# Twelve own-row units with high and low rows as one stationary operand, and another order of work at V's end

### Which function is being tuned?

```python
u = _rmsnorm(hp, g_mix[i])                       # hp: 512 prompt rows, or one sample row
q, k, v, z, xbc, dt = _split_proj(u, w_in[i])    # 2048 -> 1024 each of q, k, v, z; xbc 1536; dt 16
o_attn = _attn_out(_prompt_diff_attn(q, k, v, lam), w_subln[i], lam_init)
xs, bm, cm, dtv, a = _ssm_inputs(_causal_conv(xpad, conv_w[i], conv_b[i]), dt, dt_bias[i], a_log[i])
y, st = _ssd_chunked(xs, dtv, a, bm, cm)
mix = jnp.concatenate([o_attn, _ssm_out(y, xs, d_skip[i], z, w_ssm_norm[i])], axis=-1)
h = hp + mix @ w_out
h = h + jnp.square(jax.nn.relu(rmsnorm(h, g_ffn) @ w_up)) @ w_down
h = h + rmsnorm(p_l @ w_ple, w_ple_norm) * jax.nn.sigmoid(h @ w_ple_gate)
```

### What was edited?

The twelve units Q4 to Q7 and Z0 to Z7 form three groups. For them the 64 high rows and the 64 low rows stand side by side as one stationary operand of 128 columns (`upk`, built once by GpSimd), so that one matmul multiplies both by the high weights; a second one multiplies the 64 high rows by the low weights. That makes eight matmuls a unit instead of twelve. The two halves of the result are added in the turn, by a stacked identity. The sample's row has no column left: ScalarE multiplies each quarter of the raw unit by the sample's 128 inputs (`tmp`), GpSimd adds the quarters up over a group (`acc`), and TensorE sums the partitions in the turn. VectorE overwrites the raw unit, so its subtraction waits for ScalarE's four products. The exponentials of the lambdas move from step 3 to step 7. At V's end the splits of the first embedding unit come behind the side work of that step, the high part of the gated rows behind both, the second part's groups begin with the other pair of banks, and TensorE multiplies the first embedding unit before it turns the last V rows.

```diff
+PACKED = [u for _, _, us in OWN_GROUPS[1:4] for u in us]
 # ScalarE, behind the high part of a unit (split_hi)
+                if UNITS[w] in PACKED:
+                    m = PACKED.index(UNITS[w])
+                    act.wait_ge(init, 2)
+                    for j in range(4):
+                        if m:
+                            act.wait_ge(s_add, 4 * m - 3 + j)
+                        k = 4 * (UNITS[w][1] % 4) + j
+                        A(tmp[j], raw[SLOT[w]][:, j * 512:(j + 1) * 512], ACT.Copy, scale=us[:, k:k + 1])\
+                            .then_inc(s_prod, 1)
 # VectorE, ahead of the low part (split_lo)
+                if UNITS[w] in PACKED:
+                    dve.wait_ge(s_prod, 4 * PACKED.index(UNITS[w]) + 4)
 # GpSimd, once
+            step(tt(us, xt[:, :, SEQ], gmix, ALU.mult))
+            step(pool.tensor_copy(upk[:, :, 0:OWN], uhl[:, :, 0, PREV:SEQ]))
+            pool.tensor_copy(upk[:, :, OWN:P], uhl[:, :, 1, PREV:SEQ]).then_inc(init, 1)
 # GpSimd, at the head of every step s: sample_sums(AHEAD[s] + {1: 3, 3: 1}.get(s, 0))
+                    for j in range(4):
+                        pool.wait_ge(s_prod, 4 * m + j + 1)
+                        if m % 4 == 0 and j == 0:
+                            pool.tensor_copy(a, tmp[j]).then_inc(s_add, 1)
+                        else:
+                            tt(a, a, tmp[j], ALU.add).then_inc(s_add, 1)
+                        pool.wait_ge(s_add, 4 * m + j + 1)
 # TensorE, own_unit
+                if u in PACKED:
+                    pe.wait_ge(init, 5)
+                    for lo in (False, True) if q < 3 else (True, False):
+                        m = OWN if lo else P
+                        pe.wait_ge(lo_done if lo else hi_done, pieces(w, 0))
+                        for i in range(4):
+                            last = mm(ps[0:m, 6], upk[:, 4 * q + i, 0:m], part_of(w, lo)[:, i * 512:(i + 1) * 512],
+                                      start=q == 0 and i == 0 and not lo, stop=q == 3 and i == 3 and not lo)
+                    last.then_inc(unit_done, 1)
+                    return
 # TensorE, the turn of a group
+                    if us[0] in PACKED:
+                        pe.wait_ge(s_add, 4 * PACKED.index(us[0]) + 16)
+                        for c in range(4):
+                            cols = slice(c * P, (c + 1) * P)
+                            mm(ps[:, 7, c * N:c * N + OWN], tok[g % 2][:, cols], T["sident"], start=True, stop=True)
+                            last = mm(ps[:, 7, c * N + OWN:(c + 1) * N], acc[(g - 1) % 2][:, cols], sel2, start=True,
+                                      stop=True)
 # ScalarE and VectorE, the loop over steps
-                if s <= S_TAIL and s != S_TWO:
+                if s <= S_TAIL and s not in (S_TWO - 1, S_TWO):
                     hi_upto(AHEAD[s] + {1: 3, 3: 1}.get(s, 0))
                 if s <= S_TAIL:
                     side(s)
+                if s == S_TWO - 1:
+                    hi_upto(AHEAD[s])
+                    mix_hi()
                 if s == 3:
                     small_work()
+                if s == 7:
+                    lambdas()
 # TensorE, the second part
-                        wait_read(pe, FULL[("V", 6)])
-                        wait_read(pe, FULL[("V", 7)])
+                        wait_read(pe, FULL[("V", 6 + g // 2)])
-                    last = owned_products(ps[OWNED, g % 4], ...
+                    last = owned_products(ps[OWNED, (g + 2) % 4], ...
             for s in range(S_TWO, STEPS + 3):
+                if s == S_TWO:
+                    second_part_unit(s)
                 if s <= S_TAIL:
                     side(s)
-                if s < STEPS:
+                if S_TWO < s < STEPS:
                     second_part_unit(s)
```

More of the change, by code:

```diff
@@ L228, in build @@
         wh = {i: at(f"wh{i}", [UNIT], slot_at[i], F32R) for i in sorted(set(HSLOT))}
+        tmp = [at(f"prod{j}", [512], r_x + KEPT + j * 2048) for j in range(4)]
+        upk = at("upk", [KT, P], slot_at[SPARE], F32R)
         r_own = r_u + (N_SLOTS - N_FIRST) * block_
@@ L254, in build @@
         dtf = at("dtf", [TU], r_pg)
+        acc = [at(f"smp_acc{i}", [512], r_pg + 2112 + i * 2048) for i in range(2)]
         states = at("states", [2, 512], r_pg)
@@ L332, in build @@
         ws = sb("ws", [PAGES, NH])
-        wn = sb("wn", [NH])
+        wn, us, sel2 = sb("wn", [NH]), sb("us", [KT]), sb("sel2", [2])
         lamp = at("lamp", [2, DK], r_pg + 12096)
@@ L369, in build @@
         u_hi, u_lo = sem("u_hi"), sem("u_lo")
+        s_prod, s_add = sem("sample_products_act"), sem("sample_sums_pool")
         lam_s, lam_e = sem("lam_sums"), sem("lam_exps")
@@ L420, in build @@
         DT_EX, DT_LN, S_SIG, DEC_READY = 2, 3, 4, 5
-        msk_in, m_sub, diag = sem("decay_terms"), sem("decay_differences"), sem("diagonals")
+        ssm_pool, m_sub = sem("ssm_operands_pool"), sem("decay_differences")
+        MSK_READY, XDD_POOL, DIAG_READY = 1, 3, 5
         m_args = sem("decay_args")
@@ L427, in build @@
         XDD_READY, WIN_READY, WDD_READY, MASK_READY = 1, 2, 3, 5
-        w_fac, xdd_pool = sem("ssm_factors"), sem("ssm_operands_pool")
+        w_fac = sem("ssm_factors")
         y_vec = sem("ssm_vector")
@@ L448, in wait_dead @@
         def wait_dead(eng, slot):
+            if slot == SPARE:
+                eng.wait_ge(unit_done, W[PACKED[-1]] + 1)
             if slot in DEAD_AT:
@@ L586, in small_work, with lambdas @@
                 A(phl[:, :, 0], pin, ACT.Copy).then_inc(small_hi, 1)
+            def lambdas():
                 act.wait_ge(lam_s, 2)
@@ L592, in side @@
                 kind, t = ORDER[s]
[L593 to L596, removed]
                 if kind in ("X", "B"):
@@ L608, in side @@
                     kd, _, us = OWN_GROUPS[g]
-                    rows, width = (NC_ - 3, 256) if kd == "C" else (OWN + 1, 512)
+                    rows, width = (NC_ - 3, 256) if kd == "C" else (P if us[0] in PACKED else OWN + 1, 512)
                     act.wait_ge(unit_done, W[us[-1]] + 1)
@@ L756, in side, with mix_hi @@
                     A(mix[:, tiles, 0], ot[:, tiles], ACT.Copy).then_inc(mixa_hi, 1)
+            def mix_hi():
+                act.wait_ge(z_vec, Z_N)
+                act.wait_ge(unit_done, W_V7 + 1)
+                A(mix[:, XT:KT, 0], yt, ACT.Copy).then_inc(mixs_hi, 1)
             for s in range(STEPS + 3):
-                if s <= S_TAIL and s != S_TWO:
+                if s <= S_TAIL and s not in (S_TWO - 1, S_TWO):
                     hi_upto(AHEAD[s] + {1: 3, 3: 1}.get(s, 0))
@@ L772, in _ @@
                     act.wait_ge(tok_zero, 2)
-                    A(tok[g % 2][OWNED], ps[OWNED, g % 4], ACT.Copy).then_inc(tok_cp, 1)
+                    A(tok[g % 2][OWNED], ps[OWNED, (g + 2) % 4], ACT.Copy).then_inc(tok_cp, 1)
                 for g in ENDED.get(s - 2, []):
@@ L901, in side @@
                 kind, t = ORDER[s]
-                if s == S_TWO - 1:
-                    dve.wait_ge(mixs_hi, 1)
-                    tt(mix[:, XT:, 1], yt, mix[:, XT:, 0].bitcast(F32), ALU.subtract).then_inc(mixs_lo, 1)
                 if kind in ("X", "B", "Klo", "Vlo"):
@@ L1164, in _ @@
                     side(s)
+                if s == S_TWO - 1:
+                    lo_upto(AHEAD[s])
+                    dve.wait_ge(mixs_hi, 1)
+                    tt(mix[:, XT:, 1], yt, mix[:, XT:, 0].bitcast(F32), ALU.subtract).then_inc(mixs_lo, 1)
                 if s == 3:
                     small_work()
+                if s == 7:
+                    lambdas()
                 if s == S_TWO:
@@ L1243, in _ @@
             pool.wait_ge(x_sum, 1)
+            pool.wait_ge(g_in, 16)
+            for c in range(len(X_CHUNKS)):
+                pool.wait_ge(x_in[c], 16)
+            pool.memset(sel2[:, 0:1], 1.0)
+            step(pool.memset(sel2[:, 1:2], 0.0))
+            step(tt(us, xt[:, :, SEQ], gmix, ALU.mult))
             step(pool.memset(xr[0][:, 0:3], 0.0))
@@ L1248, in _ @@
             pool.memset(xso, 0.0).then_inc(init, 1)
+            pool.wait_ge(u_hi, KT)
+            pool.wait_ge(u_lo, KT)
+            step(pool.tensor_copy(upk[:, :, 0:OWN], uhl[:, :, 0, PREV:SEQ]))
+            pool.tensor_copy(upk[:, :, OWN:P], uhl[:, :, 1, PREV:SEQ]).then_inc(init, 1)
             pool.wait_ge(pt_in, 16)
@@ L1255, in _, with sample_sums @@
             step(pool.tensor_copy(sconv[:, :, 0:3], V["state"].rearrange("p (t i) -> p t i", i=3)))
+            added = [0]
+            def sample_sums(n):
+                while added[0] < n:
+                    u = UNITS[added[0]]
+                    added[0] += 1
+                    if u not in PACKED:
+                        continue
+                    m = PACKED.index(u)
+                    a = acc[m // 4 % 2]
+                    if m == 0:
+                        pool.wait_ge(x_red, 5)
+                    if m == 8:
+                        pool.wait_ge(own_turned, 2)
```

(23 more changed lines are left out.)

### Where does the old version spend its time?

One profiled execution on the slowest core, in us unless ns is written; L12 is line 12 of the kernel. 1 busy time (PEld: TensorE's weight loads), 2 busy tenths in 40 slices (PEclk: granted clock), 3 DMA queues, 4 the chain that ended last, 5 costly groups with the idle time before them and its releaser, 6 DMA issues.

```text
span 953.3 us, 14597 instructions; the slowest of 8 cores (941.0 to 953.3 us)
## 1 busy us (share of the span) xinstructions
PE 904.7 (95%) x5317; PEld 665.6 (70%) x5317; DVE 697.4 (73%) x574; ACT 527.9 (55%) x516; POOL 119.2 (13%) x111
## 2 busy tenths in 40 slices
PE   4988999999999999997999999999999999999995
PEld 3977899899799999997655655655555455545553
DVE  3885655556558884576699999888877777777884
ACT  5654543434113133554767877777766666666683
POOL 0010011123226730353000030000000000000000
PEclk9999999999999999998899999999999999999998
DMA  8653553435346643549899999999999999999991
GB/s 259 215 193 133 200 198 134 177 105 97 89 171 206 227 136 115 221 185 326 275 318 344 344 340 329 349 341 333 338 343 347 323 345 345 341 332 345 349 359 42
DMA packets 42021, 242.30 MB, mean 254 GB/s; under 512 B 9184, under 2 KB 9696, under 8 KB 15584
## 3 DMA queue, kind: packets, MB, share of 16 engines
q1 hardware_dynamic: 31104, 220.46, 67.4%
q0 software_dynamic: 4608, 16.78, 5.4%
q10 hardware_dynamic: 6240, 4.13, 2.0%
HBM read 239.19 MB, written 2.17 MB: 253 GB/s over the span
## 4 chain that ended last, share of the span: by engine, by line
PE 62%; DMA 21%; DVE 6%; issue 5%; ACT 4%; POOL 1%; DVEq 0%; SPq 0%; ACTq 0%; POOLq 0%
PE ps L1371 26%; DMA raw<-in_w 20%; PE ps L1431 19%; PE ps L1435 10%; DVE wl L839 3%; ACT wh L538 2%; DMA page<-in_cache_v,pidx 2%; PE ps L1485 1%; PE ps L1724 1%; ACT page L730 1%; PE ps L1553 1%; DVE vsum L1118 1%; PE ps L1665 0%; PE ps L1679 0%; PE ps L1523 0%
## 5 line engine op out<-in xcount | busy, mean ns | idle before, releaser
L839 DVE TENSOR_TENSOR wl<-raw,wh 128x2048 fp32r<-128x2048 f32 (+1 forms) x209 | 477.2, 2293 | 103.3 <-ACT wh L538 101.4
L538 ACT ACTIVATE wh<-raw 128x2048 fp32r<-128x2048 f32 (+1 forms) x209 | 391.4, 1885 | 101.6 <-DMA raw<-in_w 94.3
L1371 PE MATMUL ps<-uhl,wh 128*128 128x258 f32 x1600 | 208.1, 292 | 17.0 <-ACT wh L538 16.4
L1371 PEld LDWEIGHTS ps<-uhl,wh 128*128 128x128 f32 x1600 | 202.2, 196 | 22.6 <-issue 21.8
L1431 PE MATMUL ps<-wh,u 128*65 128x512 f32 x640 | 161.7, 394 | 1.0 <-DVE u L1217 0.5
L1431 PEld LDWEIGHTS ps<-wh,u 128*65 128x65 f32 x640 | 84.6, 136 | 58.7 <-issue 2.8
L1371 PE MATMUL ps<-uhl,wl 128*128 128x258 f32 x800 | 101.1, 283 | 0.0
L1371 PEld LDWEIGHTS ps<-uhl,wl 128*128 128x128 f32 x800 | 97.7, 189 | 0.5 <-issue 0.5
L1431 PE MATMUL ps<-wh,hid 128*65 128x512 f32 x384 | 96.7, 394 | 1.0 <-ACT wh L538 1.0
L1435 PE MATMUL ps<-wl,u 128*65 128x512 f32 x320 | 87.5, 395 | 2.5 <-DVE wl L839 2.4
L1431 PEld LDWEIGHTS ps<-wh,hid 128*65 128x65 f32 x384 | 51.3, 135 | 39.5 <-issue 4.6
(11 more groups left out here) (312 smaller groups left out, 757.3 us busy)
## 6 DMA issues: line engine op xcount, KB each, us to landing
raw<-in_w SPq DMA_DIRECT2D x203, 1024.0 KB, 17.6
xt<-in_x SPq DMA_DIRECT2D x3, 1032.0 KB, 14.0
raw<-in_w SPq DMA_DIRECT2D x6, 512.0 KB, 13.1
xt<-in_x SPq DMA_DIRECT2D x2, 516.0 KB, 9.7
tab<-in_tables ACTq DMA_DIRECT2D x1, 651.0 KB, 7.9
ht<-in_x ACTq DMA_DIRECT2D x1, 528.0 KB, 5.7
st<-in_state ACTq DMA_DIRECT2D x1, 512.0 KB, 11.3
out_ssm_p<-xdd ACTq DMA_DIRECT2D x1, 512.0 KB, 2.6
```

Of the source, the lines that this page charges most:

```text
L538: A(wh[HSLOT[w]][:, part_], raw[SLOT[w]][:, part_], ACT.Copy).then_inc(hi_done, 1)
L839: tt(wl[SLOT[w]][:, part_], raw[SLOT[w]][:, part_], wh[HSLOT[w]][:, part_].bitcast(F32), ALU.subtract).then_inc(lo_done, 1)
L1371: last = mm(ps[:, bank_pair(f) + i, 0:TH], block_of(w, k, lo), uhl[:, k, part_, i * TH:(i + 1) * TH], start=k == 0 and not lo and part_ == ...
```

### How long did it take before?

| What | Before |
|---|---|
| time, median of 3 runs | 958.87 us (956.80 to 959.88) |
| profiled execution | 954.87 us, span of the slowest core 953.3 us |
| span of the eight cores | 941.0 to 953.3 us, mean granted TensorE clock 0.985 to 0.99 |
| TensorE busy | 904.7 us (95%); VectorE 697.4 (73%), ScalarE 527.9 (55%), GpSimd 119.2 (13%) |
| 60 to 185 us | TensorE busy 121.67 of 125 us, transfers 160 GB/s |
| 440 to 455 us | TensorE busy 9.11 of 15 us, granted clock 0.73 |
| 455 to 460, 460 to 465, 465 to 470 us | transfers 280, 246, 229 GB/s |
| 500 to 550 us | TensorE busy 49.46 of 50 us, transfers 345 GB/s |
| one split of a unit, mean | ScalarE (L538) 1907 ns, VectorE (L839) 2288 ns |
| one step of the convolution (L943) and its last product (L950), mean | 752 ns and 688 ns |

### What did the forecast say?

The prediction took TensorE to bound the stretch of the twelve Q and Z units. It summed 958.9 + 3 (that stretch) - 1.5 (lambdas) - 4.5 (V's end) = 956 us, range 946 to 966.

### Did it help?

Run time went up by 2.2%.

The changed kernel took 980.26 us (979.05 to 981.0, four runs) where the kernel before took 959.19 us beside it: ratio 1.0223, 95% interval 1.0204 to 1.0241. It was forecast at 956 us.

A forecast was written before the change was run, and what follows sets the result against it.

The forecast's parts named there:

- The saving on TensorE: Stretch of the twelve Q and Z units: eight matmuls fewer save about 1.9 us a pair, 11.3 us over six.
- The exclusion: Q and Z stretch: GpSimd's additions and VectorE's operations serialize, 18.9 us per period; whole gain lost and about 3 us more.
- the way to the other side: Between X units, additions and splits serialize: period 20 us, time about 964 us; slower by over 0.3% had chance 0.32.
- V's end: After the V units: TensorE starts the first embedding unit about 6 us sooner, weight transfers lose less; 4.5 us gained.
- The lambdas: Letting the exponentials of the lambdas wait frees ScalarE early; 1.5 us gained.

### Why was the prediction wrong?

The change cost 2.2% by two causes that the runs take apart. The larger one: GpSimd's additions and VectorE's operations on two SBUF tiles shut each other out, and the packed units, with the later lambdas, make the kernel 1.3% slower without the new order (967.11 us beside 955.31 us, ratio 1.0130). The smaller one: the new order at V's end makes a transfer late that the next additions need, and alone makes the kernel 1% slower (963.39 us, ratio 1.0096). A period below is one X unit with its two packed units, and V's end is the passage from the V units to the second part of the kernel. The forecast had 1.5 us of loss for the first part, lambdas included, where it measured 11.8 us, and 4.5 us of gain for the second, where it measured 8.1 us of loss; so the second was missed by more.

**The saving on TensorE.** Forecast: eight matmuls fewer per pair of packed units, 11.3 us in all. The matmuls did go, but over four periods TensorE was busy 73.85 us where it had been 73.43 us, as its granted clock fell from 0.98 to 0.90 of 2.4 GHz, and it idled 8.6 us besides. With GpSimd's additions cut to 8 of 512 columns the period was 17.6 us on average instead of 18.4 us, so even then less than half of the 1.9 us per period came through.

**The exclusion.** Forecast: additions and VectorE's operations follow each other, 18.9 us per period, and the stretch loses its whole gain and 3 us more. The mechanism was right and the size was not: the period became 20.6 us and the loss 12 us. The step that failed is that sum. It had 9 us for GpSimd's additions, from about eight of 1.2 us each (which make 9.6 us). In the trace an undisturbed addition takes 1.3 us, and the 30 additions and two copies (0.61 us each) of four periods make 10 us per period. With VectorE's 9.8 us that is 19.8 us, and the two periods in which ScalarE loads no table took 20.3 and 19.6 us. The other two took 21.1 and 21.5 us: in each a table load of 1.28 us stands ahead of a product on ScalarE, GpSimd waits 1.7 and 1.4 us for that product, and neither engine has an addition, a split or a convolution step to do then. The sum had nothing for such waits; that the loads make these two periods longer is read from the trace and not tried alone. The forecast named periods of 20 us as the way to the other side, and gave it too little weight.

That it is the additions is shown: with them cut to 8 of 512 columns, the rows of x in the weights' queue both times, the kernel took 950.9 us instead of 967.4 us, with every product of ScalarE in place. Taking away ScalarE's wait for the additions gained nothing: with eight tiles for its products instead of four the loss stayed at 1.2%, but there ScalarE waited 4.5 to 5.0 us in three of four periods for a small copy that stood behind the additions on GpSimd, so what the wait alone costs stays open. That the engines exclude each other is read from the traces: an addition of 8 columns took 0.20 us alone and 2.31 us beside a split of 2.29 us. A run in which equally long additions spared VectorE was not made, so how much of these 16.5 us is the exclusion, and how much the additions' own time in the chain, is not shown.

The Trainium skill, page "SBUF — State Buffer", section "SBUF: two separate sides", says that VectorE and GpSimd share one pair of ports as an exclusive lock, held for a whole instruction, and that a VectorE operation with two SBUF inputs takes it against a GpSimd operation that reads SBUF. This trace agrees: a subtraction of 2.29 us took 3.13 us behind an addition, and the next addition 3.09 us behind the subtraction instead of 1.3 us.

**V's end.** Forecast: TensorE starts sooner, the weights lose less, 4.5 us gained. This step failed in its sign. On core 4 before, TensorE paused ahead of V's last turn (busy 9.11 of 15 us from 440 to 455 us), then the transfers fell to 252 GB/s from 455 to 470 us, and the core's own rows of x were issued at 460.2 us and landed 5.7 us later. The forecast counted the low rate only as a loss. On all cores before, the rows came 5.7 to 11.7 us after their issue, and on core 1, where they took 11.2 us, 410 packets of the weights passed meanwhile. After the change 2,357 of them passed on core 1, the rows came 58.5 us after their issue, and VectorE waited 19.6 us for them. That the pause is what left the transfers free is read from the traces; that the order makes the rows late, and that their lateness is its whole loss, is shown. With the order alone they came 32.9 to 57.8 us after their issue. With this transfer put into the weights' queue, the changed kernel lost 1.3% and not 2.2%; and the new order without packed units, with the transfer so moved, was faster than the kernel before, ratio 0.997 (0.9954 to 0.9985). That is about 3 us, where 4.5 us had been forecast for the order.

**The lambdas.** Forecast: 1.5 us gained, from ScalarE being free early; no row was named for it. It was not tried alone, and the trace shows no gain: from 20 to 200 us ScalarE loads a table three times before (at 60.75, 71.66 and 81.68 us on core 4) and three times after (at 60.86, 105.53 and 125.91 us on core 1), and the last two now come with GpSimd's waits of 1.7 and 1.4 us. What the move cost or gained stays open.

### What carries over to other kernels?

Before work goes to an idle GpSimd, add up what VectorE does there on two SBUF tiles: the two share the time. Take the price of an instruction from a row of its own kind, and look what else on the chain, such as a table load, leaves both without work. Before a pause is taken out of a stream, look which small transfers on other queues land in it; put them into the stream's own queue, ahead of their use, or issue them much earlier.

### What did the runs show of the hardware?

A transfer in pieces of 264 bytes on one queue, beside a queue of large weight packets that took 83.7% of the transfer engines' time, took 58.5 us; in that time its queue passed 2,208 packets and the other 2,357. With 100 packets of the weights beside it the same transfer took 5.7 us, and in line on the weights' own queue 6.1 to 9.4 us. The Trainium skill, page "DMA: Bandwidth & Descriptors", section "Queues, rings and completion order", says that each engine takes turns between the queues it has work for, a packet at a time. The near equal counts agree with turns of that kind.

TensorE's granted clock was 0.90 over the packed stretch, where the engine paused up to 2.8 us ahead of X units, and 0.98 in the same stretch of the kernel before, in which it did not pause; 497 matmuls then took 73.85 us where 513 had taken 73.43 us.
